# The LRU branch's depthwise convolution moved to TensorE, as matmuls with diagonal weights

## Chip, cores, metric

The kernel runs on 8 cores of one Trainium2 chip. Each core takes its own share of the work, and no core talks to another. The metric is the device time in microseconds of the slowest core.

## What is computed

One step of a hybrid backbone of one layer. Per core there are 512 context tokens (two prompts of 256) and a latent sequence of 2048 tokens, of which the core keeps the outputs of 1024. In each group of tokens the layer does a modulated norm, one input projection, then side by side a bidirectional gated linear recurrence (RG-LRU, 512 channels) and a spatial gating of 128-token chunks, an output projection, and a gated MLP with a width-3 convolution. The modulation itself is a product of the conditioning vectors with a weight of 1024 x 6144. What the change touches, cut from the reference:

```python
def dw_conv(x, w, b, left):
    ...
    xp = jnp.pad(x, pad)
    out = b + xp[..., 0:n, :] * w[0]
    for k in range(1, k_w):
        out = out + xp[..., k:k + n, :] * w[k]
    return out

    xc = dw_conv(xr, p["lru_conv_w"], p["lru_conv_b"], LRU_CONV_LEFT)
    r = sigmoid(xh @ w_a + b_a); i = sigmoid(xh @ w_x + b_x)     # per 64-channel block
    log_a = -LRU_C * r * jax.nn.softplus(-lam)
    a = jnp.exp(log_a)
    b = jnp.sqrt(-jnp.expm1(2.0 * log_a)) * (i * xc)
    _, h = lax.associative_scan(_lin_combine, (a, b), axis=1, reverse=reverse)
```

The convolution `xc` has four taps per channel, with zero padding. The kernel runs five taps, one of them zero, so that a reversed core uses the same program.

## The kernel before

Channels lie on the 128 partitions, tokens on the free axis, in tiles of 512 tokens. The 512 LRU channels are four blocks `c`. `A` holds the block's input of all tiles in float32, `S` is a set of float32 buffers of 128 x 512, `H` the same in bf16. Matmul results go to six PSUM banks in turn (`bank()`), norms to two more.

All work is recorded in one program order (`P.op`) and split over the engines in that order; each engine runs its own list strictly in order, and a wait is put wherever a buffer was last written or read by another instruction. So the place in the program sets what stands behind what. Weights come through a ring of six slots (`wring`, line 251 on), loaded by POOL in the order of use; a load starts when TensorE has done with what the slot held six units earlier. SP issues the loads of activations and the stores.

The order: first the prompt's norm, the first part of the modulation (`mod1`), the prompt's projection into `A` (`xr_back`), its convolution (`conv_tile`, line 405), the recurrence in both directions (`lru_dir`, line 422), and the first part of its output branch. Then norms and projections of four latent tiles. Then two things interleaved (line 704): the rest of the prompt's layer (`phase_b2`, the main thread, with the last two thirds of the modulation as four hooks in its first projections) and `sample_front` (line 646), the side thread, three steps of which follow each step of the main thread up to the MLP. The side thread convolves tile 3, then merges the backward recurrence of tile 3 with the convolution of tile 2, that of tile 2 with the convolution of tile 0, and the forward recurrence of tile 0 with the convolution of tile 1. What remains is forward of tile 1 and backward of tiles 1 and 0. The last two MLPs follow.

`conv_tile` makes one step per block `c`. Before, ScalarE multiplies the middle tap and adds the bias (line 409), VectorE adds the other four taps one after the other (line 413, recorded in the helper at line 229), and casts the result to bf16 in `H` (line 416). `lru_dir` reads `H` with its gate matmuls (`gw`, lines 432 and 433), does tanh, exp and tanh on ScalarE (lines 435 to 439) with one square on VectorE between (line 438), four square roots in one go (line 444), and then two STT and a scan per block on VectorE (lines 452 to 473). The helper for matmuls is line 218, for ScalarE line 226.

Of the kernel before, what the change touches and what calls it, by code (L numbers as in the profile page):

```python
# [8 lines left out]
AF = mybir.ActivationFunctionType  # L9
ALU = mybir.AluOpType  # L10
# [116 lines left out]
def build_program():  # L127
    ws = _build(None)
    return _build(ws)


def _build(wsched):
    nc = bass.Bass("TRN2", target_bir_lowering=False)
    P = Prog()
# [3 lines left out]
    def dram(name, shape, kind="ExternalInput", dt=F32):  # L138
        return nc.dram_tensor(name, list(shape), dt, kind=kind).ap()
# [3 lines left out]
    pp_d = dram("pp", [128, NPP])  # L143
    cvec_d = dram("cvec", [128, 16])
    bsrow_d = dram("bsrow", [1, 512])
    gw_d = dram("gw", [128, 16 * 128])
    ws_d = dram("wsT", [128, 4 * 128])
    wada_d = dram("wada", [24, 128, 2048])
# [10 lines left out]
    def sb(name, shape, dt=F32):  # L159
        return es.enter_context(nc.sbuf_tensor("sb_" + name, list(shape), dt))  # L160

    pp = sb("pp", [128, NPP])
    cvec = sb("cvec", [128, 16])
    csil = sb("csil", [128, 16], BF16)
    ones_bf = sb("ones_bf", [128, 128], BF16)
    ones_row = sb("ones_row", [1, 128])
    bsrow = sb("bsrow", [1, 512])
    gw = sb("gw", [128, 16, 128], BF16)
    wsT = sb("wsT", [128, 4, 128], BF16)
    bsbc = sb("bsbc", [128, 4, 128])  # L170
# [12 lines left out]
    S = sb("S", [128, NS, T])  # L183
    NH = 56
    H = sb("H", [128, NH, T], BF16)
    A = sb("A", [128, 4, 2052])
    ps = es.enter_context(nc.psum_tensor("psum_all", [128, 8, T], F32))
# [13 lines left out]
    def pcol(name, i=0):  # L201
        c = _off[name] + i
        return pp[:, c:c + 1]
# [3 lines left out]
    def bank():  # L207
        b = state["bank"]
        state["bank"] = (b + 1) % 6
        return b  # L210
# [6 lines left out]
    def mm(out, lhsT, rhs, start, stop, reads, writes):  # L217
        P.op("pe", lambda e: e.matmul(out, lhsT=lhsT, rhs=rhs, start=start, stop=stop), reads, writes)  # L218

    def act(out, in_, func, reads, writes, bias=None, scale=None):  # L220
        kw = {}
        if bias is not None:
            kw["bias"] = bias
        if scale is not None:
            kw["scale"] = scale
        P.op("act", lambda e: e.activation(out=out, in_=in_, func=func, **kw), reads, writes)  # L226

    def stt(out, in0, scalar, in1, op0, op1, reads, writes):
        P.op("dve", lambda e: e.scalar_tensor_tensor(out=out, in0=in0, scalar=scalar, in1=in1, op0=op0, op1=op1),  # L229
             reads, writes)  # L230
# [4 lines left out]
    def ts(out, in0, s1, s2, op0, op1, reads, writes):  # L235
        if s2 is None:
            P.op("dve", lambda e: e.tensor_scalar(out=out, in0=in0, scalar1=s1, scalar2=None, op0=op0), reads, writes)
        else:
            P.op("dve", lambda e: e.tensor_scalar(out=out, in0=in0, scalar1=s1, scalar2=s2, op0=op0, op1=op1),
                 reads, writes)  # L240
# [44 lines left out]

    P.op("sp", lambda e: e.dma_start(out=pp[:], in_=pp_d), (), ["pp"], dma="const")
    P.op("sp", lambda e: e.dma_start(out=cvec[:], in_=cvec_d), (), ["cvec"], dma="const")
    P.op("sp", lambda e: e.dma_start(out=bsrow[:], in_=bsrow_d), (), ["bsrow"], dma="const")
    P.op("pool", lambda e: e.dma_start(out=gw[:].rearrange("p a b -> p (a b)"), in_=gw_d), (), ["gw"], dma="constb")
    P.op("pool", lambda e: e.dma_start(out=wsT[:].rearrange("p a b -> p (a b)"), in_=ws_d), (), ["wsT"], dma="constb")  # L290
    P.op("dve", lambda e: e.memset(ones_bf[:], 1.0), (), ["ones_bf"])
# [13 lines left out]

    _bb = bank()
    for g in range(4):
        mm(ps[:, _bb, g * 128:g * 128 + 128], ones_row[0:1, :], bsrow[0:1, g * 128:g * 128 + 128], True, True,
           ["ones_row", "bsrow"], [("ps", _bb)])
    act(bsbc[:].rearrange("p g q -> p (g q)"), ps[:, _bb, :], AF.Copy, [("ps", _bb)], ["bsbc"])  # L310


# [91 lines left out]

    def conv_tile(akeys, segs, xc_slot, xset=0):
        for c in range(4):
            rk = ["pp", "Apad"] + [("A", c, t) for t in akeys]
            for (tc, ln, ac) in segs:
                act(S[:, xc_slot + c, tc:tc + ln], A[:, c, ac:ac + ln], AF.Identity, rk, [("S", xc_slot + c)],
                    bias=pcol("cb", c), scale=pcol("cw", 2 * 4 + c))  # L410
            for tap in (0, 1, 3, 4):
                for (tc, ln, ac) in segs:
                    stt(S[:, xc_slot + c, tc:tc + ln], A[:, c, ac - 2 + tap:ac - 2 + tap + ln], pcol("cw", tap * 4 + c),
                        S[:, xc_slot + c, tc:tc + ln], ALU.mult, ALU.add, rk + [("S", xc_slot + c)], [("S", xc_slot + c)])
            xb_ = XCB + 4 * xset + c
            P.op("dve", lambda e, c=c, xb_=xb_: e.tensor_copy(out=H[:, xb_, :], in_=S[:, xc_slot + c, :]),  # L416
                 [("S", xc_slot + c)], [("H", xb_)])
            yield

    lru_state = {"set": 0}  # L420
# [199 lines left out]
    mod1()  # L620
    xr_back(XT, rb_p, 1, H2, [0, 1], pseg)
    drain(conv_tile([0, 1], pseg, XC))
    drain(lru_dir(0, XC, [(0, 256, 0.0), (256, 256, 0.0)], lambda c: A[:, c, acols(2)], lambda c: [("A", c, 2)]))
    drain(lru_dir(1, XC, [(0, 256, 0.0), (256, 256, 0.0)], lambda c: A[:, c, acols(3)], lambda c: [("A", c, 3)]))
# [21 lines left out]
    def sample_front():  # L646

        def convg(t, slot, xs):
            return conv_tile([max(t - 1, 0), t, min(t + 1, 3)], [(0, T, 2 + t * T)], slot, xs)
# [180 lines left out]
```

How the kernel before makes its waits and increments, by code:

```python
            def body(e, mine=mine, ename=ename):  # L102
                waited = {}
                for o in mine:
                    tg = {}
                    for d in o.waits:
                        k, v = target(d)
                        if v > tg.get(k, 0):
                            tg[k] = v
                    for k, v in tg.items():
                        if waited.get(k, 0) < v:
                            e.wait_ge(sems[k], v)
                            waited[k] = v
                    ins = o.emit(e)
                    if o.signal:
                        key = ("dma", o.dma) if o.dma is not None else ("eng", o.eng)
                        ins.then_inc(sems[key], 16 if o.dma is not None else 1)
                if ename == "sp":
                    for k in final_wait_keys:
                        kk = ("dma", k)
                        if kk in totals:
                            e.wait_ge(sems[kk], totals[kk])
```

## Time and profile before

| what | us |
|---|---|
| median of 3 runs | 992.17 (991.89 to 992.61) |
| the profiled execution | 992.76 |
| its span on the slowest core (core 0) | 991.2 |
| spans of the eight cores | 981.6 to 991.2 |
| busy in the span: TensorE matmul | 665.6 |
| VectorE | 581.8 |
| ScalarE | 456.1 |

The profile is of one execution, on the slowest core. A timeline row gives the start, how long the merged group took, the engine and line, the operation with its shape, how many were merged, and in brackets how long the engine was idle before it and what released it. A line is that of the helper that recorded the operation, so the operands tell which step it is: `sb_A` as an input of a VectorE row is the convolution, `sb_gw` a gate matmul, `sb_csil` a modulation matmul, `sb_wring` a projection. Some matmul records are missing from a trace.

### The profile page before, as it was taken

The numbers are of one execution on the slowest core, as the hardware profiler recorded it, in microseconds if no ns is written. First come the engines' busy times: TensorE is split into PE (matmuls) and PEld (weight loads), VectorE is DVE, ScalarE is ACT, GpSimd is POOL, SyncE is SP. The second block draws the span as 40 slices with busy tenths as digits, with TensorE's granted clock in tenths as the row PEclk, the third lists the DMA queues.
The fourth block names the chain that finished last, engine by engine and source line by source line (L and its number), as shares of the span: only waits on it lengthen the run. The fifth ranks groups of instructions, "written<-read, shape, count | busy, mean of one in ns | idle before, by whom it ended". The sixth has DMA issues, their size and how long they took to land.

```text
span 991.2 us, 10997 instructions; the slowest of 8 cores (981.6 to 991.2 us)
## 1 busy us (share of the span) xinstructions
PE 665.6 (67%) x3080; PEld 283.8 (29%) x3080; DVE 581.8 (59%) x868; ACT 456.1 (46%) x682; POOL 95.5 (10%) x184
## 2 busy tenths in 40 slices
PE   0252425766442134639997995799979957999793
PEld 0110101213222001104443443244434432444341
DVE  3027842224659778868996134489961344899612
ACT  1245644554647276835543054555530545555302
POOL 1100000001100000001111110011112100111110
PEclk9995755777656566759999997899999978999997
DMA  8691233325992011208985998579859985798572
GB/s 158 114 161 26 43 97 120 123 86 77 168 176 49 0 21 22 42 0 129 151 140 93 143 173 205 115 126 154 138 95 146 181 221 89 128 151 138 97 126 85
DMA packets 37852, 111.65 MB, mean 113 GB/s; under 512 B 3361, under 2 KB 3617, under 8 KB 37794
## 3 DMA queue, kind: packets, MB, share of 16 engines
q0 software_dynamic: 25920, 87.70, 54.5%
q1 hardware_dynamic: 11874, 23.26, 7.2%
q8 instruction: 27, 0.44, 0.2%
q14 instruction: 31, 0.25, 0.1%
HBM read 192.33 MB, written 6.30 MB: 200 GB/s over the span
## 4 chain that ended last, share of the span: by engine, by line
PE 48%; DVE 25%; DMA 10%; issue 8%; ACT 7%; DVEq 1%; ACTq 0%; SPq 0%; POOL 0%; POOLq 0%
PE psum_all L218 48%; DVE sb_S L229 17%; DMA sb_S<-xp 3%; ACT sb_H L226 3%; DMA sb_wring<-wada 3%; DVE sb_S L233 2%; DMA sb_S<-xs 2%; DMA sb_wring<-win 2%; ACT psum_all L226 1%; DVE sb_A L470 1%; ACT sb_S L226 1%; ACT L226 1%; DVE sb_S L470 1%; DVE sb_H L229 1%; DVEq L112 1%
## 5 line engine op out<-in xcount | busy, mean ns | idle before, releaser
L218 PE MATMUL psum_all<-sb_H,sb_wring 128*128 128x512 bf16 x2272 | 556.3, 403 | 63.2 <-ACT sb_H L226 35.9
L218 PEld LDWEIGHTS psum_all<-sb_H,sb_wring 128*128 128x128 bf16 x2272 | 228.6, 102 | 388.5 <-issue 157.8
L229 DVE SCALAR_TENSOR_TENSOR sb_S<-psum_all,sb_pp,sb_S 128x504 f32<-128x504 f32 (+1 forms) x288 | 207.6, 741 | 26.7 <-ACT sb_S L226 11.0
L226 ACT ACTIVATE sb_H<-sb_S 128x512 bf16<-128x512 f32 x112 | 64.1, 621 | 244.3 <-PE psum_all L218 109.5
L218 PE MATMUL psum_all<-sb_H,sb_ones_bf 128*128 128x512 bf16 x112 | 44.9, 469 | 121.8 <-ACT sb_H L226 120.1
L226 ACT ACTIVATE sb_S<-psum_all,sb_pp 128x512 f32<-128x512 f32 x144 | 104.3, 766 | 10.1 <-PE psum_all L218 9.6
L229 DVE SCALAR_TENSOR_TENSOR sb_S<-psum_all,sb_modT,sb_S 128x512 f32<-128x512 f32 x48 | 35.7, 749 | 118.8 <-PE psum_all L218 115.8
L226 ACT ACTIVATE sb_S<-sb_S 128x512 f32<-128x512 f32 x72 | 45.4, 630 | 122.5 <-DVE sb_S L229 122.5
L229 DVE SCALAR_TENSOR_TENSOR sb_S<-sb_S,sb_w,psum_all 128x512 f32<-128x512 f32 x64 | 45.0, 745 | 73.0 <-ACT sb_H L226 59.7
L229 DVE SCALAR_TENSOR_TENSOR sb_S<-sb_A,sb_pp,sb_S 128x512 f32<-128x512 f32 (+1 forms) x96 | 63.5, 661 | 33.9 <-ACT sb_S L226 25.5
L253 POOL DMA_DIRECT2D sb_wring<-wup x72 | 38.0, 528 | 407.7 <-PE psum_all L218 407.3
L218 PE MATMUL psum_all<-sb_H,sb_gw 128*128 128x512 bf16 x64 | 28.0, 552 | 71.3 <-DVE sb_H L416 40.2
L226 ACT ACT_TABLE_LOAD x40 | 51.3, 1283 | 22.8 <-PE psum_all L218 8.4
L218 PEld LDWEIGHTS psum_all<-sb_H,sb_ones_bf 128*128 128x128 bf16 x112 | 11.2, 100 | 154.3 <-issue 149.6
L226 ACT ACTIVATE sb_H<-sb_S,sb_modT 128x512 bf16<-128x512 f32 x64 | 43.9, 720 | 24.2 <-DVE sb_S L229 24.2
L233 DVE TENSOR_TENSOR sb_H<-sb_S 128x512 bf16<-128x512 f32 x72 | 49.9, 693 | 8.4 <-ACT sb_S L226 1.2
L229 DVE SCALAR_TENSOR_TENSOR sb_S<-sb_S 128x512 f32<-128x512 f32 x64 | 43.8, 684 | 6.4 <-DVE sb_S L229 2.8
L253 POOL DMA_DIRECT2D sb_wring<-wdn x48 | 25.3, 527 | 141.0 <-PE psum_all L218 141.0
L229 DVE SCALAR_TENSOR_TENSOR sb_H<-sb_S,sb_pp,psum_all 128x512 bf16<-128x512 f32 x24 | 16.3, 743 | 34.0 <-ACT psum_all L226 34.0
L218 PE MATMUL psum_all<-sb_csil,sb_wring 128*128 128x2 bf16 x384 | 12.2, 165 | 34.8 <-DMA sb_wring<-wada 34.8
L253 POOL DMA_DIRECT2D sb_wring<-wada x24 | 12.9, 548 | 226.6 <-PE psum_all L218 226.5
L226 ACT ACTIVATE sb_S<-sb_S,sb_lamh 128x512 f32<-128x512 f32 x32 | 26.0, 813 | 16.9 <-DVE sb_A L466 12.5
(57 smaller groups left out, 362.9 us busy)
## 6 DMA issues: line engine op xcount, KB each, us to landing
sb_wring<-wup POOLq DMA_DIRECT2D x72, 512.0 KB, 6.7
sb_wring<-wdn POOLq DMA_DIRECT2D x48, 384.0 KB, 5.5
sb_wring<-wada POOLq DMA_DIRECT2D x24, 512.0 KB, 13.2
sb_S<-xs SPq DMA_DIRECT2D x6, 2048.0 KB, 9.5
sb_wring<-win POOLq DMA_DIRECT2D x22, 512.0 KB, 10.5
sb_wring<-wout POOLq DMA_DIRECT2D x12, 512.0 KB, 11.2
sb_S<-xp SPq DMA_DIRECT2D x2, 2048.0 KB, 22.1
ys<-sb_S SPq DMA_DIRECT2D x2, 2048.0 KB, 15.9
```

What stands on the lines that cost most here:

```text
L112: e.wait_ge(sems[k], v)
L218: P.op("pe", lambda e: e.matmul(out, lhsT=lhsT, rhs=rhs, start=start, stop=stop), reads, writes)
L226: P.op("act", lambda e: e.activation(out=out, in_=in_, func=func, **kw), reads, writes)
L229: P.op("dve", lambda e: e.scalar_tensor_tensor(out=out, in0=in0, scalar=scalar, in1=in1, op0=op0, op1=op1), reads, writes)
L233: P.op("dve", lambda e: e.tensor_tensor(out=out, in0=in0, in1=in1, op=op), reads, writes)
L253: P.op("pool", lambda e: e.dma_start(out=wring[:, s, 0:nel], in_=src_ap), (), [("w", s)], dma=("w", s))
L470: P.op("dve", lambda e, dst=dst, a_=AS_ + i, b_=TI_ + i, tc=tc, ln=ln, ini=ini: e.tensor_tensor_scan(out=dst[:, tc:tc + ln][:, ::-1], data ...
```

## The change

The convolution's taps become matmuls. For each block and tap VectorE scales an identity matrix by the tap's column (128 x 128, float32) into `dg`, of which there is one set of five; TensorE multiplies it with the shifted slice of `A`, in float32, and sums the five taps in one PSUM bank. ScalarE then reads that bank twice, with the bias: once into `S` (float32), once into `H` (bf16). The bias row of the gating moves into a buffer of `S`, and the identity comes by a DMA of its own.

```diff
+    ident = sb("ident", [128, 128])
+    dg = sb("dg", [128, 5, 128])
...
-    P.op("sp", lambda e: e.dma_start(out=bsrow[:], in_=bsrow_d), (), ["bsrow"], dma="const")
+    P.op("sp", lambda e: e.dma_start(out=S[0:1, 16, :], in_=bsrow_d), (), [("S", 16)], dma="const")
+    P.op("sp", lambda e: e.dma_start(out=ident[:], in_=ident_d), (), ["ident"], dma="const")
...
     def conv_tile(akeys, segs, xc_slot, xset=0):
         for c in range(4):
-            rk = ["pp", "Apad"] + [("A", c, t) for t in akeys]
+            for tap in range(5):
+                ts(dg[:, tap, :], ident[:], pcol("cw", tap * 4 + c), None, ALU.mult, None, ["pp", "ident"], [("dg", tap)])
+            b = bank()
+            rk = ["Apad"] + [("A", c, t) for t in akeys]
             for (tc, ln, ac) in segs:
-                act(S[:, xc_slot + c, tc:tc + ln], A[:, c, ac:ac + ln], AF.Identity, rk, [("S", xc_slot + c)],
-                    bias=pcol("cb", c), scale=pcol("cw", 2 * 4 + c))
-            for tap in (0, 1, 3, 4):
-                for (tc, ln, ac) in segs:
-                    stt(S[:, xc_slot + c, tc:tc + ln], A[:, c, ac - 2 + tap:ac - 2 + tap + ln], pcol("cw", tap * 4 + c),
-                        S[:, xc_slot + c, tc:tc + ln], ALU.mult, ALU.add, rk + [("S", xc_slot + c)], [("S", xc_slot + c)])
+                for tap in range(5):
+                    mm(ps[:, b, tc:tc + ln], dg[:, tap, :], A[:, c, ac - 2 + tap:ac - 2 + tap + ln],
+                       tap == 0, tap == 4, [("dg", tap)] + rk, [("ps", b)])
             xb_ = XCB + 4 * xset + c
-            P.op("dve", lambda e, c=c, xb_=xb_: e.tensor_copy(out=H[:, xb_, :], in_=S[:, xc_slot + c, :]),
-                 [("S", xc_slot + c)], [("H", xb_)])
+            act(S[:, xc_slot + c, :], ps[:, b, :], AF.Identity, [("ps", b), "pp"], [("S", xc_slot + c)], bias=pcol("cb", c))
+            act(H[:, xb_, :], ps[:, b, :], AF.Identity, [("ps", b), "pp"], [("H", xb_)], bias=pcol("cb", c))
             yield
```

The order of TensorE around the four modulation hooks (`sb_csil`), before: projections of the latent tiles and of the gating, two hooks, gate matmuls between two more projections, two hooks.

```order
L218 MATMUL psum_all<-sb_H,sb_wring 128x512 x80
L218 MATMUL psum_all<-sb_csil,sb_wring 128x2 x128
L218 MATMUL psum_all<-sb_H,sb_gw 128x512 x4
L218 MATMUL psum_all<-sb_H,sb_wring 128x512 x8
L218 MATMUL psum_all<-sb_H,sb_gw 128x512 x4
L218 MATMUL psum_all<-sb_H,sb_wring 128x512 x8
L218 MATMUL psum_all<-sb_csil,sb_wring 128x2 x128
```

The same place now:

```order
L220 MATMUL psum_all<-sb_H,sb_wring 128x512 x72
L220 MATMUL psum_all<-sb_A,sb_dg 128x512 x15
L220 MATMUL psum_all<-sb_H,sb_wring 128x512 x8
L220 MATMUL psum_all<-sb_csil,sb_wring 128x2 x128
L220 MATMUL psum_all<-sb_A,sb_dg 128x512 x5
L220 MATMUL psum_all<-sb_H,sb_gw 128x512 x4
L220 MATMUL psum_all<-sb_A,sb_dg 128x512 x5
L220 MATMUL psum_all<-sb_H,sb_wring 128x512 x8
L220 MATMUL psum_all<-sb_H,sb_gw 128x512 x4
L220 MATMUL psum_all<-sb_A,sb_dg 128x512 x5
L220 MATMUL psum_all<-sb_H,sb_wring 128x512 x8
L220 MATMUL psum_all<-sb_csil,sb_wring 128x2 x128
```

Three blocks of the convolution (15 matmuls) stand ahead of the projection that comes before the first two hooks, and three more between the first two hooks and the last two.

On VectorE, where tile 3's backward recurrence ends and tile 2's first gates are squared (`TENSOR_TENSOR sb_S<-sb_S`), before:

```order
L470 SCALAR_TENSOR_TENSOR sb_S<-sb_S,sb_pp 128x512
L249 COPY sb_carry<-sb_S 128x1
L233 TENSOR_TENSOR sb_S<-sb_S 128x512 x2
L229 SCALAR_TENSOR_TENSOR sb_S<-sb_A,sb_pp,sb_S 128x512 x4
L416 CAST sb_H<-sb_S 128x512
```

And now:

```order
L473 SCALAR_TENSOR_TENSOR sb_S<-sb_S,sb_pp 128x512
L251 COPY sb_carry<-sb_S 128x1
L235 TENSOR_TENSOR sb_S<-sb_S 128x512 x2
L239 TENSOR_SCALAR sb_dg<-sb_ident,sb_pp 128x128 x5
L235 TENSOR_TENSOR sb_S<-sb_S 128x512 x2
L239 TENSOR_SCALAR sb_dg<-sb_ident,sb_pp 128x128 x10
```

The scalings of a block's five diagonals take the place of its four STT and its cast, right behind the two gate squares; the next two squares and the scalings of two blocks follow.

## Rows read from the trace of the kernel before

**Rows 1.** Stages: length; busy of PE, PEld, DVE, ACT, POOL; clock; DMA share; GB/s.

```profile
237.00:283.00 46.00, 18.57 (x289) 11.30 (x287) 23.78 (x43) 26.13 (x34) 9.18 (x17) 0.63 1.04 164
283.00:378.00 95.00, 33.37 (x134) 15.66 (x135) 80.15 (x118) 52.15 (x70) 2.11 (x4) 0.61 0.26 46
378.00:432.00 54.00, 22.21 (x64) 7.20 (x62) 47.16 (x63) 35.92 (x51) 1.58 (x3) 0.66 0.17 30
```

**Rows 2.** Groups of instructions by form (count, busy us, mean ns, idle before).

```profile
L229 DVE SCALAR_TENSOR_TENSOR sb_S<-sb_A,sb_pp,sb_S 128x512 f32<-128x512 f32 x64 | 48.0, 750 | 19.8 <-ACT sb_S L226 14.4 <-issue 0.3
L229 DVE SCALAR_TENSOR_TENSOR sb_S<-sb_A,sb_pp,sb_S 128x256 f32<-128x256 f32 x32 | 15.5, 484 | 14.1 <-ACT sb_S L226 11.1
L226 ACT ACTIVATE sb_S<-sb_A,sb_pp 128x512 f32<-128x512 f32 x16 | 12.3, 802 | 0.0
...
L416 DVE CAST sb_H<-sb_S 128x512 bf16<-128x512 f32 x20 | 8.5, 427 | 2.3 <-PE psum_all L218 0.5 <-DVE sb_S L229 0.2
L226 ACT ACTIVATE sb_H<-psum_all 128x512 bf16<-128x512 f32 x12 | 7.0, 605 | 17.8 <-PE psum_all L218 17.8
L291 DVE MEMSET sb_ones_bf<- 128x128 bf16 x1 | 0.2, 165 | 1.2 <-PEq L133 1.2
```

**Rows 3.** Timelines of VectorE and TensorE at tile 0's first block.

```profile
304.58 3.32 DVE L229 SCALAR_TENSOR_TENSOR sb_S<-sb_A,sb_pp,sb_S 128x512 f32<-128x512 f32 x4
308.35 1.29 DVE L233 TENSOR_TENSOR sb_S<-sb_S 128x512 f32<-128x512 f32 x2
308.69 1.01 PE L218 MATMUL psum_all<-sb_H,sb_gw 128*128 128x512 bf16 x2 [7.02 <-DVE sb_H L416]
```

**Rows 4.** The float32 matmuls at the start: their line, and the timeline.

```profile
L218 PE MATMUL psum_all<-sb_bsrow,sb_ones_row x8: 416/416/547, 7.6 to 9.2; 1*128 1x128 f32 x8
7.58 1.77 PEld L218 LDWEIGHTS psum_all<-sb_bsrow,sb_ones_row 1*128 1x128 f32 x8 [7.58 <-issue]
```

**Rows 5.** Timeline of TensorE: projections at two levels of the clock.

```profile
62.15 3.81 PE L218 MATMUL psum_all<-sb_H,sb_wring 128*128 128x512 bf16 x8 [0.49 <-ACT sb_H L226]
65.75 5.00 PE L218 MATMUL psum_all<-sb_H,sb_wring 128*128 128x512 bf16 x18
257.11 3.57 PE L218 MATMUL psum_all<-sb_H,sb_wring 128*128 128x512 bf16 x8 [0.83 <-DMA sb_wring<-win]
262.18 1.92 PE L218 MATMUL psum_all<-sb_H,sb_wring 128*128 128x512 bf16 x8
```

**Rows 6.** Timeline of ScalarE: a table load, and two sets of gates.

```profile
96.44 1.28 ACT L226 ACT_TABLE_LOAD   x1
291.00 0.68 ACT L226 ACTIVATE sb_S<-psum_all,sb_hba 128x512 f32<-128x512 f32 x1
295.22 0.81 ACT L226 ACTIVATE sb_S<-sb_S,sb_lamh 128x512 f32<-128x512 f32 x1
352.14 0.81 ACT L226 ACTIVATE sb_S<-sb_S,sb_lamh 128x512 f32<-128x512 f32 x1
```

**Rows 7.** Timeline of SP's first issue of activations, and the page's DMA issues.

```profile
2.35 0.39 SPq L340 DMA_DIRECT2D sb_S<-xp  x1
sb_wring<-wup POOLq DMA_DIRECT2D x72, 512.0 KB, 6.7
```

**Rows 8.** Timelines of POOL's weight issues and of TensorE's hook matmuls.

```profile
239.76 1.63 POOL L253 DMA_DIRECT2D sb_wring<-wada  x3 [3.28 <-PE psum_all L218]
264.64 1.79 POOL L253 DMA_DIRECT2D sb_wring<-wada  x3 [8.91 <-PE psum_all L218]
266.49 0.54 PE L218 MATMUL psum_all<-sb_csil,sb_wring 128*128 128x2 bf16 x16 [1.61 <-DMA sb_wring<-wada]
281.92 0.56 PE L218 MATMUL psum_all<-sb_csil,sb_wring 128*128 128x2 bf16 x16 [2.53 <-DMA sb_wring<-wada]
```

**Rows 9.** Timeline of VectorE: first gating add, and tile 1's forward recurrence.

```profile
338.15 0.69 DVE L233 TENSOR_TENSOR sb_S<-psum_all,sb_bsbc 128x512 f32<-128x512 f32 x1
382.12 0.69 DVE L229 SCALAR_TENSOR_TENSOR sb_S<-sb_S 128x512 f32<-128x512 f32 x1 [0.17 <-DVE sb_S L229]
```

More of the change, by code:

```diff
@@ L145, in _build @@
     bsrow_d = dram("bsrow", [1, 512])
+    ident_d = dram("ident", [128, 128])
     gw_d = dram("gw", [128, 16 * 128])
@@ L165, in _build @@
     ones_bf = sb("ones_bf", [128, 128], BF16)
+    ident = sb("ident", [128, 128])
+    dg = sb("dg", [128, 5, 128])
     ones_row = sb("ones_row", [1, 128])
-    bsrow = sb("bsrow", [1, 512])
     gw = sb("gw", [128, 16, 128], BF16)
@@ L307, in _build @@
     for g in range(4):
-        mm(ps[:, _bb, g * 128:g * 128 + 128], ones_row[0:1, :], bsrow[0:1, g * 128:g * 128 + 128], True, True,
-           ["ones_row", "bsrow"], [("ps", _bb)])
+        mm(ps[:, _bb, g * 128:g * 128 + 128], ones_row[0:1, :], S[0:1, 16, g * 128:g * 128 + 128], True, True,
+           ["ones_row", ("S", 16)], [("ps", _bb)])
     act(bsbc[:].rearrange("p g q -> p (g q)"), ps[:, _bb, :], AF.Copy, [("ps", _bb)], ["bsbc"])
@@ L801 @@
             "xs": np.ascontiguousarray(xs.T), "xp": np.ascontiguousarray(xp.reshape(512, 1024).T),
-            "pp": pp, "cvec": cvec, "bsrow": np.ascontiguousarray(bs.reshape(1, 512)),
+            "pp": pp, "cvec": cvec, "ident": ident, "bsrow": np.ascontiguousarray(bs.reshape(1, 512)),
             "gw": gwm.reshape(128, 2048), "wsT": wsT,
```

## The prediction

> **What bounds the kernel now.** I read the busy time by stage first, then the chain of waits, then the order of work on each engine in the two stretches that hold the convolution. No engine is full over the whole span, so the stages must be taken one by one [rows 1]. From 237 to 283 us the DMA share is 1.04: TensorE sits in the modulation hooks and waits for weight units. From 283 to 378 us the DMA is idle (0.26) and VectorE is busy 80 of 95 us, TensorE only 33: here VectorE is the bound. In the prompt's part the convolution alone is 15.5 us of STT on VectorE [rows 2]. After 443 us TensorE is the bound, and nothing of the change lies there.
>
> I call the convolution of one 128-channel block of one tile a **unit**: 4 for the prompt, 16 for the latent tiles, numbered in program order: tile 3 is 1 to 4, tile 2 is 5 to 8, tile 0 is 9 to 12, tile 1 is 13 to 16. Before, a unit is 4 STT of 0.75 us and a cast of 0.43 on VectorE, from its first STT to the next work 3.8 us (304.58 to 308.35), and an activation of 0.80 on ScalarE [rows 2, 3]. Units 1 to 6 lie inside the DMA-bound stretch, 7 to 16 inside the VectorE-bound one. Two habits of the old order matter. VectorE never waits for TensorE in a unit. And TensorE's gate matmuls wait only for casts ("<-DVE sb_H L416"), so the gates of the next half are computed on ScalarE while VectorE still works off the last one [rows 3].
>
> **What is removed.** On VectorE 64 STT of 750 ns (48.0 us), 32 of 484 ns (15.5 us) and 20 casts (8.5 us); on ScalarE 16 activations from A (12.3 us) and 8 of half size [rows 2].
>
> **What is added.** (a) 100 scalings of 128x128 on VectorE. No such row exists; a memset of 128x128 takes 0.165 us, the cast of four times the columns 0.43 [rows 2]. I take 0.2, the memset being the same size, so 1.0 us per unit, bounds 0.8 and 2.1. (b) 40 evictions from PSUM on ScalarE, nearest row 0.60 us [rows 2]: 24 us against something over 12.3 removed. (c) The matmuls, which are float32. The only float32 row is the bias broadcast: 4 matmuls in the program are 8 records, and they start 0.23 us apart (7.6 to 9.2, seven steps) for 128 columns [rows 4]. The clock column prints full speed there, but it has no event before 65.6 us, and 8 bf16 matmuls of 512 columns take 3.81 us up to 65.75, and the 24 after them (18 of them have a record) 5.00; so the engine was at its lower level, 1.2 GHz, until then [rows 5]. A bf16 matmul of 512 columns at 1.2 GHz is 0.43 us, or 0.107 per 128 columns: a float32 record takes twice that, and there are two of them. Scaled by columns, a 512-column matmul is 2 x 4 x 0.213 = 1.71 us at 1.2 GHz and 0.85 at 2.4; a unit of five is **8.5 or 4.3 us**. The lower bound: the weight loads of the same row are also 0.22 apart (1.77 us for 8) [rows 4]; if they set the pace, the columns may pass at the bf16 rate and a unit is 4.3 or 2.1 us. I take the upper pair, because bf16 time goes with the columns here and the float32 row is the only one of its kind.
>
> The Trainium skill (FP8 and Floating Point Precision, TensorE Precision Notes) says that true FP32 takes four passes through the array; by that rule the price is the upper pair and the sum stays as below. The Trainium skill (Perfetto Trace Analysis, Engine Utilization) instead only halves the output rate for FP32_LOW_HIGH; by that a unit is 4.3 or 2.1 us, which is the first rival. The row shows a doubled record and two of them, as the first page has it, but cannot exclude the weight load.
>
> The clock: TensorE's level rose about 3 us after work began at 257.11 (8 matmuls in 3.57 us, the next 8 in 1.92) and on average over the two stretches it stands at 0.63 and 0.61 [rows 1, 5]. So a unit that follows a wait runs some 3.2 us at the lower level and then at the upper: 3.2 + (1 - 3.2/8.5) x 4.3 = 5.9, I say **6.0**; one that follows other matmuls closely costs **4.3 to 4.5**.
>
> **The waits that come in.** There is one set of five diagonals. The scalings of a unit wait until TensorE has finished the unit before, and what stands behind them on VectorE waits too; and TensorE, in order, waits in each unit for scalings that stand behind the gate multiplies of the last half, which wait for ScalarE. So the gates can no longer run ahead.
>
> *Prompt.* Projections end at 70.75 [rows 5]. 4 units of 2 x 5 matmuls of 256 columns are 17.1 us at 2.4 GHz: 87.8. The gate matmuls now stand behind all of them. ScalarE evicts the last unit (1.3), loads its table (1.28) and does four blocks of three activations at 2.1 us: 98.8, one more table until the square roots; before, that table load began at 96.4 [rows 6]. **+3 us**, bounds -6 (half price) and +20 (all at 1.2 GHz). The new DMA of 64 KB is issued ahead of the prompt's load, which starts the chain at 2.35: one issue is 0.39 us [rows 7]. **+0.5**. The bias row's move to another buffer costs nothing; it lands under the same 30 us wait.
>
> *To the end of the modulation hooks.* TensorE reaches units 1 to 3 at 237.1 (two groups of 8 matmuls, 1.72 each, before 238.7) at full clock: 12.8 us. The next 8 projections end at 251.7 instead of 238.9. That frees a weight slot: POOL issued the next load at 239.76, just behind it [rows 8]. It will be 252.3; a lone unit takes 6.7 us to land, later ones 3.1 each (266.49 to 281.92 is five) [rows 7, 8]: three of the eight hook units are still to come then, so the eighth is done at 265.7. Unit 4, after a wait: 271.8. Unit 5 must wait for the gates of blocks 0 and 1: eviction 1.4, first tanh to last exp 5.0 (291.00 to 296.03) [rows 6], multiply and scaling 1.1: 279.3 to 285.3. Unit 6 waits for 8 projections (2.5), a Gelu with its table (1.9) and the same 6.1: 295.9 to 301.9. The last 8 projections end at 304.4, before 264.1. POOL's three issues at 264.64 were freed by this [rows 8]; they move to about 305, though the ring of six slots has long been loaded up to there. 6.7 + 2 x 3.1 later, plus the last 16 matmuls, the hooks end at 318.4 instead of 282.5: **+36**.
>
> *From there to the next direction's scans* (second STT of own forward, 382.12 before, so 99.6 us [rows 9]). Units 7 to 16: 6, 4.3, 6, 6, 4.3, 4.5, 6, 6, 4.5, 4.5 = 52. The gaps ahead of them: 0.5 and 0.2; 10 twice (8 or 16 projections 2.0, Gelu with table 1.9, 5.0, 1.1) ahead of units 9 and 10; 2 and 3 (projections; square roots, then two VectorE blocks); 8.7 ahead of 13 (no table load); 16 ahead of 14, where the gating and its norm stand (338.15 to 352.95 on VectorE and ScalarE before, plus 1.2) [rows 6, 9]; 3.2 and 2.1. Together 56. Then a projection (1.8), the first gate matmul (0.6), a table, four blocks of 2.1 and the first square root: 14. Sum 122: **+23**. Of the 28 us that VectorE is freed of here (10 x 3.8 less 1.0), nothing is left on the path, as VectorE is no longer what ends last.
>
> Afterwards VectorE leads again (47 of 54 us, [rows 1]) and nothing changes. The sum: 3 + 0.5 + 36 + 23 = +62. The profiled execution took 992.8, which is 0.6 over the median of the three runs: 1055, or **1054 us** beside the median.
>
> **Rivals.** *Half price.* Lone units 3.7, close ones 2.2: hooks -13, later stretch -20, prompt -9: 1012. For it speaks the weight-load spacing; against it, that bf16 rows go with columns. *Lower level throughout*, if TensorE with its gaps never holds 2.4 GHz: units 1 to 3 +13, eight lone ones +2.5 each, five close ones +4.1 each, prompt +17: 1124. [...] *Faster*: if a unit on TensorE is done before VectorE asks for the next scalings, VectorE keeps its lead from 283 to 378 us and only its saving counts: 28 there and 6 in the prompt, 958. The point is a unit at or under the 3.8 us that it replaces on VectorE, with the gates still running ahead; the order of the scalings behind the gate multiplies speaks against it even at a price of nothing, since the gaps alone are 70 of the 99.6 us and the hooks would still be late. *The change is hidden*: half price, the upper level throughout (eight lone units 1.5 less each, 1000) and half a us off each of 16 gaps, 992. That it does not do what it says can be set aside: all 96 STT are gone from the order.
>
> **How the numbers follow.** Forecast 0.70, half price 0.12, lower level 0.08, faster 0.07, hidden 0.03. Within 0.2% (2 us, about what a measurement here can tell) is the hidden case alone; slower 0.90. The forecast's own range is 1030 to 1080 (a us more or less on each of some 20 gaps and units). The half price reaches to 1010, part of the lower-level case to 1095: **1010 to 1095** leaves out the faster and hidden cases and the upper part of the slow clock.
>
> **What would show it.** Right: float32 records of about 0.43 us at full clock, 10 to a unit; the last hook matmuls near 318; VectorE's share from there to the scans down from 84% to about half, with scalings that wait for TensorE and TensorE waiting for dg; POOL's issue now near 252 and 305. Wrong: records near 0.21, units back to back without waits, or hooks that end before 300 with a stretch after them under 100 us.

## The result and the profile after

The changed kernel takes **1063.8 us** (median of 9 runs, from 1062.05), the kernel before 992.36 beside it (10 runs). The ratio is **1.0719, 95% interval 1.0707 to 1.0731**: 71 us slower. The profiled execution took 1064.45 us, its span 1062.9 on core 6, the slowest here; the rows of the kernel before are of core 0, the slowest there. (On core 0 of the changed kernel the hooks end at 320.88 and the span is 1061.2.) The highest times of these 9 runs (up to 1120) and of the kernel before beside later experiments belong to disturbed executions, which the ratios leave out.

The busy time of the engines on the page of the changed kernel:

```profile
PE 761.2 (72%) x3320; PEld 332.4 (31%) x3320; DVE 534.9 (50%) x852; ACT 465.5 (44%) x698; POOL 95.3 (9%) x184
```

VectorE lost 47 us of work, ScalarE gained 9, TensorE gained 96. The groups by form that answer to [rows 2] (busy us, mean ns of one, idle time before them and its releaser):

```profile
L220 PE MATMUL psum_all<-sb_A,sb_dg 128*128 128x512 f32 x160 | 92.9, 742 | 49.1 <-DVE sb_dg L239 49.1
...
L239 DVE TENSOR_SCALAR sb_dg<-sb_ident,sb_pp 128x128 f32<-128x128 f32 x100 | 23.6, 283 | 38.5 <-PE psum_all L220 37.0
...
L220 PE MATMUL psum_all<-sb_A,sb_dg 128*128 128x256 f32 x80 | 17.4, 378 | 0.0
```

The 80 matmuls of 512 columns are 160 records. The two idle columns on the right are the new waits: TensorE idles 49 us for diagonals, VectorE 37 us for TensorE to let go of them. Neither existed before.

The stages [rows 1], with the same columns (length; busy of PE, PEld, DVE, ACT, POOL; clock; DMA share; GB/s), cut where the changed kernel has the same places: the prompt's units, unit 1 to the end of the modulation hooks, from there to own forward's scans, and the scans:

```profile
71.70:89.00 17.30, 17.30 (x82) 15.08 (x81) 4.29 (x15) 4.57 (x8) 0.53 (x1) 1.00 0.43 76
236.00:321.00 85.00, 46.74 (x352) 23.80 (x350) 9.57 (x38) 28.10 (x38) 9.06 (x18) 0.76 0.55 88
321.00:450.00 129.00, 86.07 (x245) 37.80 (x245) 61.61 (x124) 61.89 (x86) 2.63 (x5) 0.79 0.20 35
450.70:503.00 52.30, 19.08 (x51) 6.12 (x51) 43.20 (x56) 34.18 (x49) 1.05 (x2) 0.66 0.13 22
```

From the hooks to the scans VectorE now works 62 of 129 us (48%, it was 84%), and the DMA share in the stretch of the hooks fell from 1.04 to 0.55: the same weights are spread over 85 us instead of 46, because their issue now waits longer for TensorE (POOL's rows below). TensorE's timeline in these two stretches (start, length, group, count; in brackets the idle time before it and its releaser):

```profile
71.76 17.44 PE L220 MATMUL psum_all<-sb_A,sb_dg 128*128 128x256 f32 x80
...
236.59 13.04 PE L220 MATMUL psum_all<-sb_A,sb_dg 128*128 128x512 f32 x30
...
266.90 5.97 PE L220 MATMUL psum_all<-sb_A,sb_dg 128*128 128x512 f32 x10 [0.91 <-DVE sb_dg L239]
...
280.19 6.15 PE L220 MATMUL psum_all<-sb_A,sb_dg 128*128 128x512 f32 x10 [6.46 <-DVE sb_dg L239]
...
296.11 6.73 PE L220 MATMUL psum_all<-sb_A,sb_dg 128*128 128x512 f32 x10 [7.17 <-DVE sb_dg L239]
...
319.90 0.56 PE L220 MATMUL psum_all<-sb_csil,sb_wring 128*128 128x2 bf16 x16 [3.85 <-DMA sb_wring<-wada]
321.70 11.87 PE L220 MATMUL psum_all<-sb_A,sb_dg 128*128 128x512 f32 x20 [1.23 <-DVE sb_dg L239]
...
342.19 7.58 PE L220 MATMUL psum_all<-sb_A,sb_dg 128*128 128x512 f32 x10 [6.01 <-DVE sb_dg L239]
...
359.73 7.34 PE L220 MATMUL psum_all<-sb_A,sb_dg 128*128 128x512 f32 x10 [7.35 <-DVE sb_dg L239]
...
368.65 4.46 PE L220 MATMUL psum_all<-sb_A,sb_dg 128*128 128x512 f32 x10
...
392.61 6.27 PE L220 MATMUL psum_all<-sb_A,sb_dg 128*128 128x512 f32 x10 [6.01 <-DVE sb_dg L239]
```

These are the prompt's units, units 1 to 3, then 4, 5, 6, the last hook, 7 with 8, 9, 10, 11 and 13. (Units 12 and 14, left out, take 7.48 and 6.94 us behind 3.40 and 7.11 of idle.) Ten records at full speed are 4.46 us (unit 11, which follows other matmuls without a wait); a unit behind 6 or 7 us of idle takes 6.2 to 7.6. What fills that idle time stands on VectorE, here ahead of unit 9 (342.19), and after unit 10 (359.73) began:

```profile
341.05 0.69 DVE L235 TENSOR_TENSOR sb_S<-sb_S 128x512 f32<-128x512 f32 x1 [1.42 <-ACT sb_S L228]
341.65 1.06 DVE L239 TENSOR_SCALAR sb_dg<-sb_ident,sb_pp 128x128 f32<-128x128 f32 x5
...
361.88 0.29 DVE L239 TENSOR_SCALAR sb_dg<-sb_ident,sb_pp 128x128 f32<-128x128 f32 x1 [1.62 <-PE psum_all L220]
```

The gate square waits for ScalarE, and the next unit's five scalings (1.06 us) stand behind it. So what follows is a loop in which every engine waits once: unit on TensorE, eviction and gates on ScalarE, squares and scalings on VectorE, unit on TensorE. The last row is a scaling for unit 11 that waits until TensorE, in unit 10, has finished with the old diagonal.

The weight issues [rows 8] moved as the units did, from 239.76 and 264.64 to:

```profile
252.24 1.63 POOL L255 DMA_DIRECT2D sb_wring<-wada  x3 [16.14 <-PE psum_all L220]
...
305.11 1.63 POOL L255 DMA_DIRECT2D sb_wring<-wada  x3 [37.93 <-PE psum_all L220]
```

The hooks end at 320.46 (282.48 before), and own forward's second STT [rows 9], 382.12 before, is here:

```profile
450.68 0.69 DVE L231 SCALAR_TENSOR_TENSOR sb_S<-sb_S 128x512 f32<-128x512 f32 x1 [0.66 <-ACT sb_S L228]
```

So 38 us are lost up to the hooks and 68.6 up to this row; the rest of the span, 612.2 instead of 609.1 us, holds 3 more.

### The profile page after: what moved, and what is told of

It reads as the page before. It is cut to its first block, busy times and chain, and to the rows that moved or that the text cites. A ratio compares the mean times of both kernels' runs of the same rounds, so it can differ in the third digit from the quotient of the medians.

```text
span 1062.9 us, 11612 instructions; the slowest of 8 cores (1045.1 to 1062.9 us)
## 1 busy us (share of the span) xinstructions
PE 761.2 (72%) x3320; PEld 332.4 (31%) x3320; DVE 534.9 (50%) x852; ACT 465.5 (44%) x698; POOL 95.3 (9%) x184
## 4 chain that ended last, share of the span: by engine, by line
PE 54%; DVE 18%; issue 9%; ACT 9%; DMA 8%; DVEq 1%; ACTq 0%; SPq 0%
PE psum_all L220 54%; DVE sb_S L231 11%; ACT sb_H L228 4%; DMA sb_wring<-wada 3%; DMA sb_S<-xp 3%; ACT sb_S L228 3%; DVE sb_S L235 2%; ACT psum_all L228 1%; DVE sb_A L473 1%; ACT L228 1%; DVE sb_A L469 1%; DMA sb_S<-xs 1%; DVE sb_H L231 1%; DVEq L112 1%; DVE sb_A L235 1%
## 5 line engine op out<-in xcount | busy, mean ns | idle before, releaser
L228 ACT ACTIVATE sb_S<-psum_all,sb_pp 128x512 f32<-128x512 f32 x164 | 118.3, 756 | 139.9 <-PE psum_all L220 139.5
L220 PE MATMUL psum_all<-sb_A,sb_dg 128*128 128x512 f32 (+1 forms) x240 | 110.3, 621 | 49.1 <-DVE sb_dg L239 49.1
L220 PEld LDWEIGHTS psum_all<-sb_A,sb_dg 128*128 128x128 f32 x240 | 52.5, 224 | 102.3 <-issue 99.9
L235 DVE TENSOR_TENSOR sb_S<-sb_S 128x512 f32<-128x512 f32 x44 | 29.7, 689 | 69.3 <-ACT sb_S L228 68.0
L220 PE MATMUL psum_all<-sb_H,sb_gw 128*128 128x512 bf16 x64 | 22.6, 438 | 31.5 <-ACT sb_S L228 18.3
L239 DVE TENSOR_SCALAR sb_dg<-sb_ident,sb_pp 128x128 f32<-128x128 f32 x100 | 23.6, 283 | 38.5 <-PE psum_all L220 37.0
## 6 DMA issues: line engine op xcount, KB each, us to landing
sb_wring<-wada POOLq DMA_DIRECT2D x24, 512.0 KB, 12.7
```

Of the source, the lines that this page charges most:

```text
L235: P.op("dve", lambda e: e.tensor_tensor(out=out, in0=in0, in1=in1, op=op), reads, writes)
```

## The experiments

**Theory:** the time is lost in the loop above. It was thought to need two things at once, diagonals that are scaled behind the gates (one set, a wait per unit) and a unit that is long. **Rivals:** the price alone (4.5 to 7.5 us per unit for the 3.8 it replaces), or the wait alone. The first four experiments take them apart.

### One: no scaling inside the units, float32 price kept

The five diagonals are scaled once, ahead of all units; every block then uses block 0's taps, so the convolution's values are other ones.

```diff
+    for tap in range(5):
+        ts(dg[:, tap, :], ident[:], pcol("cw", tap * 4), ...)
-            for tap in range(5):
-                ts(dg[:, tap, :], ident[:], pcol("cw", tap * 4 + c), ...)
```

> Five diagonals are scaled once, at the start, and never again: every block uses the taps of block 0, so the convolution's values are not the reference's; nothing else is left out. TensorE's float32 matmuls, their number and their order stay. My theory (TensorE's units and the waits for scalings that stand behind the gate squares lie in series): the gaps ahead of the units close, the gates run ahead again, hooks end near 302 us, total about 1000 us (985 to 1015). Rival A (the price of the float32 matmuls on TensorE is the loss, the waits only follow from it): the total stays above 1045. Rival B (two evictions per unit on ScalarE are the loss): above 1045 as well, with ScalarE's share from the hooks to the scans near 0.9.

Measured: 996.89 us, ratio 1.0052 (1.0032 to 1.0071). TensorE's timeline for units 5, 9 and 10:

```profile
272.19 4.46 PE L220 MATMUL psum_all<-sb_A,sb_dg 128*128 128x512 f32 x10
...
314.30 4.46 PE L220 MATMUL psum_all<-sb_A,sb_dg 128*128 128x512 f32 x10
321.20 4.46 PE L220 MATMUL psum_all<-sb_A,sb_dg 128*128 128x512 f32 x10
```

No wait for `sb_dg` is left, these units run at 4.46, and of the 71 us over the kernel before 5 remain. So the price alone does not make the loss, and neither do the two evictions of each unit on ScalarE (rival B), which are all still there: ScalarE's share from the hooks to the scans is 0.75.

### Two: two sets of diagonals, all values kept

The next unit's scalings are put right behind the present unit, ahead of the gate squares, into a second set that lies in `dg` and a free part of `S`.

```diff
+            if unit["n"] == 0:
+                scale_diag(0)
...
+                    mm(ps[:, b, tc:tc + ln], diag(n_, tap), A[...], ..., [("dg", n_ % 2, tap)] + rk, ...)
+            if n_ < 19:
+                scale_diag(n_ + 1)
```

> The change with two sets of diagonals; the scalings of the next unit are recorded right behind a unit's matmuls, ahead of the gate squares, and fill the other set. Float32 price and all values stay. My theory: the same as with diagonals scaled once, plus at most the scalings' own time where VectorE leads: about 1002 us (985 to 1020). Rival A (price of float32 on TensorE): above 1045. Rival C (VectorE's 24 us of scalings are what costs): about 1045, at least 20 us over the run with diagonals scaled once.

Measured: 1001.16 us, ratio 1.0094 (1.006 to 1.0129). The view of waits names these two between the diagonals and TensorE (in total, times, longest):

```profile
DVE sb_dg L239 <- PE psum_all L220: 23.3, 8, 9.4
...
PE psum_all L220 <- DVE sb_dg L239: 1.7, 1, 1.7
```

VectorE still waits (rows of the set in `S` bear that name and hold another 4.6 us), but TensorE's wait went from 49.1 us to 1.7. With the same work and values, 62 of the 71 us go with the second set and the earlier place of the scalings, which were changed together and not taken apart. All 100 scalings are still made, and the time is 4 us over the first experiment's, so VectorE's work on them (rival C) is not the loss.

### Three: bf16 matmuls, one set of diagonals and its order kept

`A` is written as bf16 and the diagonals are bf16, so both are rounded.

```diff
-    dg = sb("dg", [128, 5, 128])
+    dg = sb("dg", [128, 5, 128], BF16)
-                    mm(ps[:, b, tc:tc + ln], dg[:, tap, :], A[:, c, ac - 2 + tap:ac - 2 + tap + ln],
+                    mm(ps[:, b, tc:tc + ln], dg[:, tap, :], abf(c, ac - 2 + tap, ln),
```

> The projections are evicted into A as bf16 (every second half word) and the diagonals are bf16, so each matmul is one bf16 pass; scalings, waits and order stay as in the change. Values are rounded to bf16 before the convolution. My theory (series of units and waits): units 1 to 3 take 3.3 us instead of 13.0, the hooks end near 298 us, ten later units take about 20 us instead of 61 while their gaps stay near 70: total about 1003 us (990 to 1018). Rival (the waits for the scalings alone are the loss and TensorE's own time lies under them): 1045 or more.

Measured: 1010.44 us, ratio 1.0185 (1.015 to 1.0221). Units 6 and 11 on TensorE's timeline, and the group by form:

```profile
270.34 2.29 PE L220 MATMUL psum_all<-sb_A,sb_dg 128*128 128x512 bf16 x5 [7.17 <-DVE sb_dg L239]
...
330.21 1.39 PE L220 MATMUL psum_all<-sb_A,sb_dg 128*128 128x512 bf16 x5
```

```profile
L220 PE MATMUL psum_all<-sb_A,sb_dg 128*128 128x512 bf16 x80 | 31.5, 549 | 57.8 <-DVE sb_dg L239 57.8
```

The gaps did not shrink (57.8 us of idle for diagonals; 49.1 in the changed kernel), the units did, from 92.9 us to 31.5. Of these 61 us 53 show in the time: with one set of diagonals most of a unit's length is on the path. Against the kernel before, the wait alone stands at +18 us, the price alone at +5, both together at +71. What each of them costs is read against a kernel that has neither, which is the next one.

### Four: both taken away

bf16 as above, and all 20 diagonals scaled once ahead of the units, each with its own taps.

```diff
+    for c in range(4):
+        for tap in range(5):
+            ts(diag(c, tap), ident[:], pcol("cw", tap * 4 + c), ..., [("dg", c)])
-            for tap in range(5):
-                ts(dg[:, tap, :], ident[:], pcol("cw", tap * 4 + c), ...)
```

> bf16 units as above and all twenty diagonals scaled once at the start, so neither the price nor the waits are left; values are rounded to bf16 before the convolution. My theory: VectorE is relieved of 72 us of which about 10 count in the prompt's part (ScalarE's chain takes over) and about 25 to 30 in the stretch after the hooks; the hooks shift by the 3 us of three units: 955 us (945 to 975). Rival B (evictions on ScalarE): no gain, 985 or more.

Measured: 959.97 us, ratio **0.9676** (0.9642 to 0.9709), faster than both kernels. Two units and the last hook on TensorE's timeline:

```profile
251.42 1.30 PE L220 MATMUL psum_all<-sb_A,sb_dg 128*128 128x512 bf16 x5
...
276.99 0.56 PE L220 MATMUL psum_all<-sb_csil,sb_wring 128*128 128x2 bf16 x16 [3.13 <-DMA sb_wring<-wada]
...
308.04 2.29 PE L220 MATMUL psum_all<-sb_A,sb_dg 128*128 128x512 bf16 x5 [0.57 <-ACT sb_H L228]
```

The hooks end at 277.55, ahead of the kernel before, and TensorE waits for no diagonal. This is the prediction's rival *faster* (958 there): a unit shorter than the 3.8 us it replaces, with the gates running ahead again. Its condition had both halves right, and the changed kernel meets neither.

This is the kernel with neither the float32 price nor the wait. Against it the price alone (first experiment) costs 37 us, the wait alone (third) 50, and both (the change) 104. So 87 of the 104 us are the two costs added up, and only some 16 come from having both at once: the theory was too strong there. Against the kernel before, either one looks small because the 32 us that this kernel saves hide most of it. Two evictions a unit on ScalarE remain here too, so its rival falls again.

### Five to seven: where the time is lost

The convolution goes back to VectorE in one place at a time. For units 1 to 3 alone (`conv_mixed` convolves three blocks with the old code and the fourth with the new; the other two runs have the old code, `conv_dve`, in its place, one for `t >= 2`, which is tiles 3 and 2, the other for all latent tiles):

```diff
-            return conv_tile([max(t - 1, 0), t, min(t + 1, 3)], [(0, T, 2 + t * T)], slot, xs)
+            return (conv_mixed if t == 3 else conv_tile)([max(t - 1, 0), t, min(t + 1, 3)], ...)
```

> The change, but units 1 to 3 (the three that stand on TensorE ahead of the modulation hooks) are convolved on VectorE as before. My theory: their 13 us on TensorE delayed the release of a weight slot one for one, so the first two hooks start near 239 us again, everything behind moves up by 10 to 13 us: 1050 to 1054 us. Rival (the weight stream has slack there, or the wait is made up at the hooks' end, which is set by the loads): 1060 to 1065, as the change.

Measured: 1049.03 us, ratio 1.0575 (1.0544 to 1.0605), 1 us under the range of the theory. The hooks end 12.7 us earlier, at 307.72:

```profile
254.02 0.57 PE L220 MATMUL psum_all<-sb_csil,sb_wring 128*128 128x2 bf16 x16 [2.60 <-DMA sb_wring<-wada]
...
307.16 0.56 PE L220 MATMUL psum_all<-sb_csil,sb_wring 128*128 128x2 bf16 x16 [2.98 <-DMA sb_wring<-wada]
```

Unit 4 follows 11.4 us earlier (255.49 instead of 266.90). The three units, which nothing makes wait, cost their full length because the next weight slot is freed by the projections behind them: POOL's three issues come at 239.67 again instead of 252.24.

Tiles 3 and 2 on VectorE:

> The change for the prompt and latent tiles 0 and 1 only; tiles 3 and 2 (units 1 to 8) are convolved on VectorE as before. My theory: hooks end near 283 us as before, the stretch from unit 9 to the scans of tile 1 stays as in the change (108 us): total about 1023 us (1012 to 1032), so some 40 of the 71 us lie ahead of unit 9. Rival (the loss goes with the number of units and not with their place: 8 of 16 latent units): about 1028, with hooks that end later than 290 us.

Measured: 1026.49 us, ratio 1.0332 (1.0301 to 1.0363). The last hook and unit 9:

```profile
280.79 0.56 PE L220 MATMUL psum_all<-sb_csil,sb_wring 128*128 128x2 bf16 x16 [2.19 <-DMA sb_wring<-wada]
...
303.51 7.54 PE L220 MATMUL psum_all<-sb_A,sb_dg 128*128 128x512 f32 x10 [13.19 <-DVE sb_dg L239]
```

The hooks end at 281.35, where they ended before, and 38 us are back; the other 33 belong to the prompt and units 9 to 16. The time alone would not tell this theory from its rival (1023 and 1028); the end of the hooks does.

All latent tiles on VectorE, the prompt alone on TensorE:

> The change for the prompt alone; all latent units on VectorE as before. My forecast's term: +3 us at the prompt and +0.5 for the DMA ahead of the prompt's load, so ratio 1.003 to 1.005 to the kernel before. Rival (the shift vanishes in the wait for the latent tiles' loads or the hooks' weights): ratio 0.999 to 1.002. Rival (the prompt's units run at the lower clock): ratio 1.015 or more.

Measured: 995.37 us, ratio 1.0008 (0.9988 to 1.0029). The rival held: the prompt's term is nothing that can be measured. Its units take 17.44 us as in the changed kernel. On core 0 TensorE's norm sums at 142.94 come at 145.70, 2.8 us late; behind them ScalarE waits for the load of the next latent tile in both kernels, and the delay shrinks to 0.9. These are its rows on core 0, before and in this run, and the first hooks on the slowest core (238.71 before):

```profile
155.65 4.26 ACT L226 ACTIVATE sb_H<-sb_S 128x512 bf16<-128x512 f32 x8 [7.26 <-DMA sb_S<-xs]
...
156.53 4.27 ACT L228 ACTIVATE sb_H<-sb_S 128x512 bf16<-128x512 f32 x8 [5.18 <-DMA sb_S<-xs]
...
238.13 1.74 PE L220 MATMUL psum_all<-sb_csil,sb_wring 128*128 128x2 bf16 x64
```

### Eight and nine: why lone units take 6.2 to 7.6 us

The granted clock in stretches inside units 5, 9 and 11 of the changed kernel (columns as in the stages):

```profile
280.20:286.20 6.00, 6.00 (x11) 2.52 (x12) 0.63 (x4) 0.00 (x0) 0.00 (x0) 0.73 0.37 74
342.20:349.60 7.40, 7.40 (x10) 2.98 (x11) 0.52 (x3) 0.00 (x0) 0.00 (x0) 0.59 0.01 2
368.65:373.00 4.35, 4.35 (x12) 1.70 (x10) 2.23 (x4) 4.32 (x6) 0.00 (x0) 1.00 0.00 0
```

Unit 9 is 3.1 us over 4.46, so it ran 6.2 us at the lower of the two levels (1.2 instead of 2.4 GHz); 0.41 missing of the clock over 7.4 us gives 6.1. By the same working unit 5 stayed low for 3.4. Does the idle time ahead of a unit make it slow, or its own float32 work? Matmuls that compute nothing of use were put into the gaps, into the bank that the unit overwrites.

```diff
+            unit["n"] += 1
+            if unit["n"] - 4 in (5, 6, 9, 10, 13, 14):
+                for _w in range(14):
+                    mm(ps[:, b, :], ones_bf[:], gw[:, 0:4, :], True, True, ["ones_bf", "gw"], [("ps", b)])
```

> The change with 14 more bf16 matmuls (of constants, into the bank that the unit then overwrites) in the gap ahead of units 5, 6, 9, 10, 13 and 14, so that TensorE works while it waits for the scalings. My theory: these units were 6.2 to 7.6 us long because they began at the lower level of the clock; they take 4.5 now and the total falls by 8 to 14 us, to 1050 to 1056. Rival (a unit after a gap is long because each tap waits for its scaling, or the fillers themselves come in the way): 1062 or more.

Measured: 1060.98 us, ratio 1.0691 (1.0663 to 1.0719): 3 us less than the change instead of 8 to 14, between the theory's range and the rival's. The timeline shows that it was too short a filler, not a test; here ahead of unit 5:

```profile
279.33 3.19 PE L220 MATMUL psum_all<-sb_gw,sb_ones_bf 128*128 128x512 bf16 x14
285.95 6.23 PE L220 MATMUL psum_all<-sb_A,sb_dg 128*128 128x512 f32 x10 [3.44 <-DVE sb_dg L239]
```

I had sized the fillers at the lower level (14 x 0.43 = 6 us), but they follow the gate matmuls and ran at full clock, 3.19 us. TensorE then idled another 2.9 to 4.2 us, and five of the six units took 6.2 to 7.3 again; unit 14, behind a filler of 4.17 us and 3.14 of idle, took 4.53. So the filler was made longer: `range(28 if unit["n"] % 2 else 33)`.

> The 14 fillers of the run before ended 2.9 to 4.2 us ahead of their unit, and five of six units were as slow as without them (6.2 to 7.3 us). Here 28 fillers stand ahead of units 5, 9 and 13, and 33 ahead of units 6, 10 and 14 (at 0.216 us each, 16 more fill the 2.9 to 3.4 us that stayed idle, 19 more the 4.1). Theory (a unit is slow because TensorE had been idle ahead of it, and the granted clock then comes up some us late): the six units take about 4.5 us each, 27 instead of the 41 of the changed kernel; of these 14 us some 3 are given back where a filler runs past the scalings, so 1051 to 1056 us, 0.993 or less of the change, and the granted clock is 1.00 in the six units. Rival (float32 units are held at the lower level for their own load, whatever stands ahead of them): the units stay at 6 to 7 us and the time at 1061 or above.

Measured: 1050.21 us, ratio 1.0579 (1.0562 to 1.0597), 14 us less than the changed kernel and a little under the theory's range. Units 5 and 6:

```profile
275.85 6.21 PE L220 MATMUL psum_all<-sb_gw,sb_ones_bf 128*128 128x512 bf16 x28
282.47 4.53 PE L220 MATMUL psum_all<-sb_A,sb_dg 128*128 128x512 f32 x10 [0.41 <-DVE sb_dg L239]
...
289.43 7.29 PE L220 MATMUL psum_all<-sb_gw,sb_ones_bf 128*128 128x512 bf16 x33
296.66 4.53 PE L220 MATMUL psum_all<-sb_A,sb_dg 128*128 128x512 f32 x10
```

The six units take 27.1 us (five of 4.53, one of 4.46) instead of 41.0, at a granted clock of 1.00, and the 13.9 between them is the size of the gain (elsewhere some us went both ways: unit 4 took 1.5 more, unit 16 1.7 more, unit 12 1.3 less). So a unit's length is on the path, and what makes these six long is the idle time ahead of them, not their own float32 work.

## Why the prediction was right, and where its terms were off

It said 1054 us (1010 to 1095), slower with 0.90; 1063.8 came, for the reason named: the gates can no longer run ahead, and the hooks and the stretch behind them both grow. By its steps:

- *The price of a unit* (8.5 or 4.3 us, chosen over half of that): 4.46 at full clock, so the *half price* falls. A bf16 unit takes 1.30 at full clock where TensorE works right up to it, and a filler 0.22 per 512 columns (6.21 / 28); a float32 matmul takes 0.89 (4.46 / 5), four times as long, in two records. The Trainium skill (FP8 and Floating Point Precision, TensorE Precision Notes) has true FP32 as four passes, and the trace agrees. The Trainium skill (Perfetto Trace Analysis, Engine Utilization) halves the output rate for FP32_LOW_HIGH; by that a unit would be an estimated 2.2 us (5 x 2 x 0.22). One record does take twice a bf16 matmul (0.45 against 0.22), but each matmul is two of them, so the measurement decides against that price here.
- *Lower level throughout* falls too: unit 11 ran at 1.00, and units 1 to 3 took 13.04 us, 4.35 each.
- *A scaling*, taken as 0.2 us: five take 1.06 (1.0 predicted). An eviction into `H`, taken as 0.60, takes 0.68.
- *Prompt, "+3 us", and the DMA ahead of its load, "+0.5"*: the 17.1 us of matmuls were 17.4, but the shift all but ends in the wait for the latent tiles' loads; the kernel with the prompt alone on TensorE gives 1.0008. The step that failed took a delay as lasting without asking what the next work waits for.
- *To the end of the hooks, "+36"*: +38. POOL's issues were due at 252.3 and 305 and came at 252.24 and 305.11; the eighth hook unit was due to be done at 265.7 and was at 266.00. Units 5 and 6 were 6.15 and 6.73 instead of 6.0 each.
- *From there to the scans, "+23"*: +30.6 (130.2 us instead of 122). The gaps are right (130.2 less 61 of units is 69, predicted 70), the units are not: *"a unit that follows a wait runs some 3.2 us at the lower level ... I say 6.0"*. Units 7 to 16 take 61 us instead of 52: units 9, 10, 12 and 14 stayed at the lower level for 5.0 to 6.2 us. This is the mis-sized term, +9. Of it 3.0 is unit 12, which was priced at 4.5 as one without a wait. The 3.2 us were read too short from [rows 5]: between the two groups of 8 projections stand four gate matmuls that the prediction left out (row below), and they still run at the lower level (granted clock 0.50 from 257.1 to 262.2 us, 0.99 behind). So the row itself had 5.1 us at the lower level from 257.11. In the long filler's run units 9, 10, 13 and 14 take 4.46 to 4.53, but units 7 and 12, which had no filler, stay long (7 and 8 together 11.78, 12 alone 6.23).
- *"Afterwards ... nothing changes"*: 3 us more. Of these 2.0 lie in the MLPs between 711 and 848 us, where the same work takes 137.1 us instead of 135.1 at a lower granted clock (0.96 and 0.93 in its two parts, 0.99 and 0.96 before). The first experiment, float32 too, has them as well (137.3); the two kernels with bf16 units do not (135.1 and 135.2). Why is open.

The row left out of [rows 5], from the kernel before:

```profile
260.48 1.90 PE L218 MATMUL psum_all<-sb_H,sb_gw 128*128 128x512 bf16 x4
```

The sum: 62 predicted, less 3.5 for the prompt, plus 2, 7.6 and 3, is 71.

The rival *faster* was the useful one. Its two conditions, a unit under 3.8 us and gates that run ahead, are what the fourth experiment built.

## What to carry to other kernels

Moving work to an engine with room is worth nothing if its operands are made, one set at a time, behind the work of the engine that was to be relieved: the two then take turns, and most of each unit's length counts. Make constants once or a step ahead, with their own buffers, before counting the busy time saved (here 71 us lost, 9 with a second set, 32 gained with all diagonals made once and bf16; made once at the float32 price, the kernel was still 5 us over the one before). And price a short burst behind a wait at the lower clock for the whole time that the rows show, not for the shortest seen.

## What the runs showed of the hardware

- The same ten float32 records took 4.46 to 7.58 us in one execution, by the lower level's share of them: from 3.0 us (unit 4, 5.97) to 6.2 (unit 9). Why it differs from unit to unit was not settled; 6.0 us of idle stood ahead of both unit 9 (7.58) and unit 13 (6.27). Unit 12, behind 3.4 us of idle on every core, took 4.53 us on cores 1, 3 and 5 and 7.24 to 7.48 on the other five in this execution.
- A burst that ends some us ahead of a unit mostly did not help: behind 3.2 us of full-clock fillers and 3.44 of idle, unit 5 took 6.23, as long as without fillers; behind fillers up to 0.41 us ahead of it, 4.53. One unit went the other way: unit 14, behind 4.17 us of fillers and 3.14 of idle, took 4.53.
- Matmuls that compute nothing made a kernel 14 us faster. They mend a symptom: without the wait (first experiment) the same six units take 4.46 to 4.85 unaided.
